# Experts placed by load on the chip, the last four with 64 token slots and the two halves in one stationary block

## What was changed

The routing sorts the experts by their number of tokens (ties by index). Keys, gates and the place where an expert's weights begin in HBM are permuted with one-hot products on VectorE, and SyncE reads that place from a register for each expert. The first four places keep the form of before. The last four ("small") have 64 slots: the stationary block of 128 columns holds 64 tokens' high half and the same 64 tokens' low half, so two products per weight tile (by w high and w low) do for all. The two halves of the output are added by a product with a stacked identity (`fold`), which also transposes. All four small experts are gathered together. The number of passes is two if an expert has more than 128 tokens or if more than four experts have more than 64, else one. The weights of each expert now lie in HBM without being interleaved with the next one's.

```diff
+LARGE_FORM, SMALL = 4, 64
...
+            dve.tensor_tensor(busier, per_place(load), per_expert(load), ALU.is_gt).then_inc(V_.h, V_.one("busier"))
+            dve.tensor_reduce(rank, busier, AX.X, ALU.add).then_inc(V_.h, V_.one("rank"))
+            dve.tensor_tensor(placed, per_place(rank), per_expert(iota), ALU.is_equal).then_inc(V_.h, V_.one("placed"))
+            dve.tensor_tensor(v4(key_placed), both(placed), all_places(key_own), ALU.mult).then_inc(V_.h, V_.one("key_placed"))
+            dve.scalar_tensor_tensor(placed_at, placed, 3.0 * FFE_UNITS, per_place(iota), ALU.mult, ALU.mult)\
+                .then_inc(V_.h, V_.one("placed_at"))
...
+            dve.scalar_tensor_tensor(cnt[:, 2:3], cnt[:, 1:2], (P + 0.5) / (LARGE_FORM + 0.5), cnt[:, 0:1], ALU.mult, ALU.max)\
+                .then_inc(V_.h, V_.one("cnt0"))
...
# SyncE
+                    row = at + (base + q) if i is None else at + i * RING + (base + q)
+                    sp.dma_start(slots[:, n % RING, :], parts[bass.ds(row, 1), :, :].rearrange("a p n -> p (a n)"))\
+                        .then_inc(x_loaded[n % RING].h, 16)
...
# TensorE, product
+                    if small(e):
+                        for j in range(KT // 2):
+                            k = which * (KT // 2) + j
+                            x = small_x[:, k, e - LARGE_FORM, :, :].rearrange("p h s -> p (h s)")
+                            for g, w in enumerate((wh, wl)):
+                                mm = pe.matmul(pair_bank(U), x, w[:, j, :], start=k == 0 and g == 0, stop=k == KT - 1 and g == 1)
+                        mm.then_inc(x_used.h, 1)
+                        return
...
+                def fold(U, i):
+                    e, u = divmod(U, n_units)
+                    pe.wait_ge(tcop.h, e + 1 if u < 6 else min(e + 2, N_EXP))
+                    pe.wait_ge(zc.h, i * 2 + copied_of(U))
+                    for j in range(4):
+                        mm = pe.matmul(turn_bank(U)[:, j * CH:(j + 1) * CH], both_halves[:, j * P:(j + 1) * P], C("eye64"),
+                                       start=True, stop=True)
                     mm.then_inc(ht.h, 1)
...
# TensorE, down
+                        if small(U // n_units):
+                            h = small_halves[:, U % 2, j, :, :].rearrange("p h s -> p (h s)")
+                            pairs = ((h, wh), (h, wl))
...
# TensorE, order of a small unit
+                    if small(U // n_units):
+                        fold(U, i)
+                        if U < N - 1:
+                            product(U + 1, n, i, 0)
+                            product(U + 1, n + 1, i, 1)
+                        down(U, n + 2 if U < N - 1 else n, i, times)
+                        return
...
# ScalarE
+                def small_body(U, i, times):
+                    act.wait_ge(x_used.h, i * RING + pair_of(U))
+                    act.activation(both_halves, pair_bank(U), ACT.Copy).then_inc(zc.h, 1)
+                    split(3 * U + 3, i)
+                    act.wait_ge(ht.h, i * 2 + (U + 1))
+                    act.activation(gated[:, U % 2, :], turn_bank(U)[:, 0:P], ACT.Silu).then_inc(si.h, 1)
...
+                    split(3 * U + 4, i)
+                    act.wait_ge(hp.h, i * 2 + (U + 1))
+                    act.activation(small_halves[:, U % 2, :, 0, :], v3(small_hid[:, U % 2, :], 2), ACT.Copy).then_inc(hh.h, 1)
+                    split(3 * U + 5, i)
...
# VectorE
+                def small_body(U, i, times):
+                    split(3 * U + 3, i)
+                    dve.wait_ge(si.h, i * 2 + (U + 1))
+                    dve.tensor_tensor(small_hid[:, U % 2, :], turn_bank(U)[:, P:2 * P], gated[:, U % 2, :], ALU.mult)\
+                        .then_inc(hp.h, 1)
...
+                    dve.wait_ge(hh.h, i * 2 + (U + 1))
+                    dve.tensor_tensor(small_halves[:, U % 2, :, 1, :], v3(small_hid[:, U % 2, :], 2),
+                                      small_halves[:, U % 2, :, 0, :].bitcast(F32), ALU.subtract).then_inc(ac.h, 1)
```

More of the change, by code:

```diff
@@ L2454, in experts @@
         W = lambda: a.take(2 * N_EXP, 2)
-        lg, v1, o1, v2, o2, l2, sel = (W() for _ in range(7))
+        lg, v1, o1, v2, o2, l2, sel, key_own, gate_own = (W() for _ in range(9))
         st = [a.take(2, 2) for _ in range(8)]
-        cnt = a.take(2)
+        cnt = a.take(4)
+        load, rank, begins, crowded = (a.take(N_EXP) for _ in range(4))
+        busier, placed, placed_at = (a.take(N_EXP * N_EXP, N_EXP) for _ in range(3))
+        key_placed, gate_placed = (a.take(2 * N_EXP * N_EXP) for _ in range(2))
         rin, shifted = S("router_loaded"), S("norm_shifted")
@@ L2464, in experts @@
                    [f"{x}1" for x in ("m", "v", "w", "x", "o")] + ["dif", "sel", "one", "inv", "g2", "s0", "s1", "s2",
-                                                                 "tok0", "key0", "key1", "cnt0", "cnt1", "passes", "tok1"])
+                                                                 "tok0", "load", "key0", "busier", "key1", "rank",
+                                                                 "most", "placed", "crowded", "key_placed", "placed_at",
+                                                                 "key", "begins", "crowd", "order", "cnt0", "cnt1",
+                                                                 "gate_placed", "passes", "gate", "tok1"])
         A_ = Steps(S("route_act"), ["t0", "e", "t1"])
@@ L2552, in _ @@
             dve.wait_ge(V_.h, V_.s.m)
-            dve.tensor_tensor(gate, v1, v2, ALU.add).then_inc(V_.h, V_.one("s2"))
+            dve.tensor_tensor(gate_own, v1, v2, ALU.add).then_inc(V_.h, V_.one("s2"))
             def split_tokens(tt):
@@ L2570, in _ @@
-            dve.wait_ge(V_.h, V_.s.m)
-            dve.tensor_copy(passes[:, :], cnt[:, 1:2]).then_inc(V_.h, V_.one("passes"))
+            counts = bank(1)[:, 16:24]
+            per_place = lambda v: v.rearrange("p (o e) -> p o e", o=1).broadcast_to((P, N_EXP, N_EXP))
+            per_expert = lambda v: v.rearrange("p (e o) -> p e o", o=1).broadcast_to((P, N_EXP, N_EXP))
+            both = lambda v: v.rearrange("p (a r) e -> p a r e", a=1).broadcast_to((P, 2, N_EXP, N_EXP))
+            all_places = lambda v: v.rearrange("p t (o e) -> p t o e", o=1).broadcast_to((P, 2, N_EXP, N_EXP))
@@ new lines, in _ @@
+            v4 = lambda v: v.rearrange("p (t r e) -> p t r e", t=2, r=N_EXP)
+            dve.scalar_tensor_tensor(load, counts, float(N_EXP), iota, ALU.mult, ALU.subtract).then_inc(V_.h, V_.one("load"))
+            dve.scalar_tensor_tensor(key_own, v3(bank(1)[:, 0:16], 2), 1.0, sel, ALU.add, ALU.mult)\
+                .then_inc(V_.h, V_.one("key0"))
+            dve.wait_ge(V_.h, V_.at("load"))
+            dve.tensor_tensor(busier, per_place(load), per_expert(load), ALU.is_gt).then_inc(V_.h, V_.one("busier"))
@@ new lines, in _ @@
+            dve.wait_ge(V_.h, V_.at("key0"))
+            dve.tensor_scalar(key_own, key_own, 1.0, None, ALU.subtract).then_inc(V_.h, V_.one("key1"))
+            dve.wait_ge(V_.h, V_.at("busier"))
+            dve.tensor_reduce(rank, busier, AX.X, ALU.add).then_inc(V_.h, V_.one("rank"))
+            dve.tensor_reduce(cnt[:, 0:1], counts, AX.X, ALU.max).then_inc(V_.h, V_.one("most"))
+            dve.wait_ge(V_.h, V_.at("rank"))
+            dve.tensor_tensor(placed, per_place(rank), per_expert(iota), ALU.is_equal).then_inc(V_.h, V_.one("placed"))
@@ new lines, in _ @@
+            dve.tensor_reduce(key, v4(key_placed), AX.X, ALU.add).then_inc(V_.h, V_.one("key"))
+            dve.wait_ge(V_.h, V_.at("placed_at"))
+            dve.tensor_reduce(begins, placed_at, AX.X, ALU.add).then_inc(V_.h, V_.one("begins"))
+            dve.tensor_reduce(cnt[:, 1:2], crowded, AX.X, ALU.add).then_inc(V_.h, V_.one("crowd"))
+            dve.wait_ge(V_.h, V_.at("begins"))
+            dve.tensor_copy(order, begins).then_inc(V_.h, V_.one("order"))
+            dve.wait_ge(V_.h, V_.at("crowd"))
@@ new lines, in _ @@
+            dve.scalar_tensor_tensor(cnt[:, 2:3], cnt[:, 1:2], (P + 0.5) / (LARGE_FORM + 0.5), cnt[:, 0:1], ALU.mult, ALU.max)\
+                .then_inc(V_.h, V_.one("cnt0"))
+            dve.wait_ge(V_.h, V_.at("cnt0"))
+            dve.tensor_scalar(cnt[:, 3:4], cnt[:, 2:3], P + 0.5, 1.0, ALU.is_gt, ALU.add).then_inc(V_.h, V_.one("cnt1"))
+            dve.tensor_tensor(v4(gate_placed), both(placed), all_places(gate_own), ALU.mult)\
+                .then_inc(V_.h, V_.one("gate_placed"))
+            dve.wait_ge(V_.h, V_.at("cnt1"))
@@ L2572, in _ @@
+            dve.tensor_copy(passes[:, :], cnt[:, 3:4]).then_inc(V_.h, V_.one("passes"))
+            dve.wait_ge(V_.h, V_.at("gate_placed"))
+            dve.tensor_reduce(gate, v4(gate_placed), AX.X, ALU.add).then_inc(V_.h, V_.one("gate"))
             split_tokens(1)
-        routed, passes_made, tokens_split = V_.h, V_.at("passes"), V_.at("tok1")
```

(117 more changed lines are left out.)

27 lines of the change are left out of this document (12 added, 15 removed).

## What the kernel has to compute

```python
logits = (xt @ router).astype(jnp.float32)
top_logit, top_e = lax.top_k(logits, TOP_K)      # TOP_K = 2 of 8 experts
gates = jax.nn.softmax(top_logit, axis=-1)
...
xl = xl + g2 * _moe_swiglu(hl, moe_router[j], moe_w_gate[j], moe_w_up[j], moe_w_down[j])
```

## Where the time went without the edit

| what | value |
|---|---|
| median of 3 runs | 2841.38 us (2839.22 to 2843.99) |
| span of the profiled execution | 2832.6 us |
| PE busy | 2693.5 us (95%) |
| DVE busy | 1943.2 us (69%) |
| ACT busy | 1476.1 us (52%) |
| DMA over the span | 581.79 MB, mean 205 GB/s |
| chain of waits: PE L2710, PE L2736 | 22%, 11% of the span |
| weight part loads (ring<-parts) | 539 of 1024 KB, 4.8 us from issue to landing |
| unit of the experts | 3 parts = 3.15 MB; 112 units |

### Its profile

One profiled execution on the slowest core, in us unless ns is written; L12 is line 12 of the kernel. 1 busy time (PEld: TensorE's weight loads), 2 busy tenths in 40 slices (PEclk: granted clock), 3 DMA queues, 4 the chain that ended last, 5 costly groups with the idle time before them and its releaser, 6 DMA issues.

```text
span 2832.6 us, 50425 instructions
## 1 busy us (share of the span) xinstructions
PE 2693.5 (95%) x21334; PEld 2274.1 (80%) x21334; DVE 1943.2 (69%) x2308; ACT 1476.1 (52%) x1755; POOL 101.7 (4%) x74
## 2 busy tenths in 40 slices
PE   7998898999999978799999999999999899989999
PEld 5875776888768768778888888888888779988999
DVE  4456865222454667588898989889898666666766
ACT  4354243222333533377777777777777455454544
POOL 1100000000012000110000000000000000000000
PEclk9998999999999999899999999999999999999999
DMA  9424002222234230099999999999998334542453
GB/s 377 186 75 194 34 2 89 91 103 90 98 122 167 80 153 4 15 361 367 344 368 344 362 350 352 366 344 368 357 360 327 153 120 179 193 153 99 166 183 119
DMA packets 81947, 581.79 MB, mean 205 GB/s; under 512 B 9288, under 2 KB 11088, under 8 KB 11856
## 3 DMA queue, kind: packets, MB, share of 16 engines
q1 hardware_dynamic: 78480, 571.48, 53.5%
q10 hardware_dynamic: 3264, 7.33, 0.7%
HBM read 577.73 MB, written 1.05 MB: 204 GB/s over the span
## 4 chain that ended last, share of the span: by engine, by line
PE 85%; DVE 8%; ACT 2%; issue 2%; PEld 1%; PEldq 0%; POOL 0%; DMA 0%; POOLq 0%; ACTq 0%; DVEq 0%; SPq 0%
PE banks L2710 22%; PE banks L2736 11%; PE banks L3101 9%; PE banks L1259 9%; PE banks L1039 8%; PE banks L1285 4%; PE banks L1073 4%; PE banks L1716 3%; PE banks L3465 2%; PE banks L2279 1%; PEld banks L859 1%; DVE ring_split L311 1%; PE banks L2720 1%; PE banks L529 1%; PE banks L3137 1%
## 5 line engine op out<-in xcount | busy, mean ns | idle before, releaser
L2919 DVE TENSOR_TENSOR ring_split<-ring,arena_split 128x2048 fp32r<-128x2048 f32 x336 | 769.5, 2292 | 113.9 <-ACT arena_split L2830 105.3
L2830 ACT ACTIVATE arena_split<-ring 128x2048 fp32r<-128x2048 f32 x336 | 644.5, 1919 | 55.0 <-PE banks L2736 51.4
L311 DVE TENSOR_TENSOR ring_split<-ring,arena_split 128x2048 fp32r<-128x2048 f32 x139 | 327.8, 2359 | 307.0 <-ACT arena_split L305 307.0
L305 ACT ACTIVATE arena_split<-ring 128x2048 fp32r<-128x2048 f32 x141 | 268.9, 1908 | 87.0 <-PE banks L1259 74.0
L2710 PE MATMUL banks<-arena_split,mix_split 128*128 128x512 f32 x896 | 303.8, 401 | 0.0
L2710 PE MATMUL banks<-arena_split 128*128 128x512 f32 x896 | 299.8, 397 | 3.6 <-DVE ring_split L2919 3.0
L2736 PE MATMUL banks<-arena_split 128*128 128x512 f32 x896 | 297.2, 392 | 1.0 <-DVE arena_split L2949 1.0
L2736 PEld LDWEIGHTS banks<-arena_split 128*128 128x128 f32 x896 | 168.2, 188 | 43.1 <-issue 4.4
L2710 PEld LDWEIGHTS banks<-arena_split 128*128 128x128 f32 x896 | 168.3, 188 | 39.3 <-DVE ring_split L2919 3.7
L1039 PE MATMUL banks<-mix_split,ring_split 128*128 128x256 f32 x704 | 199.1, 283 | 0.0
L1039 PE MATMUL banks<-h_split,arena_split 128*128 128x256 f32 x704 | 197.6, 281 | 0.0
(11 more groups left out here) (444 smaller groups left out, 5396.5 us busy)
## 6 DMA issues: line engine op xcount, KB each, us to landing
ring<-parts SPq DMA_DIRECT2D x539, 1024.0 KB, 4.8
arena<-bias ACTq DMA_DIRECT2D x2, 2048.0 KB, 8.9
x_buf<-xt SPq DMA_DIRECT2D x2, 1024.0 KB, 6.5
arena<-parts SPq DMA_DIRECT2D x2, 1024.0 KB, 17.3
constants<-con SPq DMA_DIRECT2D x1, 1824.0 KB, 15.6
out<-x_buf ACTq DMA_DIRECT2D x4, 256.0 KB, 2.2
arena<-lora ACTq DMA_DIRECT2D x2, 256.0 KB, 5.1
arena<-gate ACTq DMA_DIRECT2D x2, 256.0 KB, 5.5
```

Source lines behind the costliest of these rows:

```text
L305: act.activation(high[:, m % depth, :], slots[:, n % RING, :], ACT.Copy).then_inc(w_high.h, w_high.one(times))
L311: dve.tensor_tensor(low_slots[:, n % RING, :], slots[:, n % RING, :], high[:, m % high.shape[1], :].bitcast(F32), ALU.subtract).then_inc(w ...
L2830: act.activation(high[:, m % 3, :], slots[:, m % RING, :], ACT.Copy).then_inc(wh_ok.h, 1)
L2919: dve.tensor_tensor(low_slots[:, m % RING, :], slots[:, m % RING, :], high[:, m % 3, :].bitcast(F32), ALU.subtract).then_inc(wl_ok.h, 1)
```

## Forecast, written ahead of the run

The weight stream was to replace TensorE as the limit in the last four experts: 22 us gained there, some 7 from scatters and gathers, about 2 in the tail, about 3 lost in routing; -28 us gives 2813 us, range 2796 to 2832.

## Measured

Faster: a run takes 0.58% less time than it did.

The changed kernel took 2818.61 us (median of 5 runs, 2817.92 to 2827.15) against 2839.22 us for the kernel before (median of 5 runs, 2833.95 to 2843.99): ratio 0.9942, 95% interval 0.9929 to 0.9954. It is faster by 0.6%, some 16 us by the ratio. One pass was made over the experts, as before. The profiled executions differ by the same amount, 2816.1 us of span against 2832.6 us.

What follows compares the result with a forecast made beforehand.

Steps and rivals of the forecast that it cites:

- TensorE stops setting the pace: In the last four experts' 56 units, 12 of 36 products go, about 2.8 us; TensorE then needs some 6.3 us a unit.
- The limit passes to the weight stream, and 0.4 us a unit are kept: Last four experts: weight loads at 378 GB/s, 8.32 us a unit, become the limit; 56 x 0.4 = 22 us gained.
- Scatters and gathers vanish under the stream, -7 us: In the last four experts, scatters and gathers that TensorE paid for on top hide under weight loads, some 7 us gained.
- The tail, -2 us: The tail was claimed to lose about 2 us.
- The routing, +3 us: In the routing, on which everything waits, some 14 more short VectorE steps at 0.2 us each cost about 3 us.
- Two passes: If more than four experts have over 64 tokens, all experts run twice: about 950 us more, some 3770 us.
- The danger of a lower clock: TensorE, now idle at times, might be granted a lower clock; called a smaller danger, given no size or chance.

## Review

### Why the prediction was right in its total and wrong in its parts

The prediction was 2813 us, from a sum of -28 us; measured were 2818.6 us, and about -16 us by the ratio. An expert is 14 units. In the last four experts the length of a unit is read as the distance between two Silus on ScalarE, 55 steps in all. The first five steps of an expert are called closing steps, since the results of the expert before are scattered and added to x there; the other 35 are called later steps.

**The main cause of the outcome.** The 35 later steps gained 35.1 us, 1.0 us each, because TensorE had a third fewer products to make: a plain one took 8.5 to 8.6 us before and 7.65 us after, and some 4 us more are a gather that two of these experts no longer need. The 20 closing steps lost 17.2 us of it, 16 of them because TensorE ran at the lower of its two clocks: ten steps with a granted clock of 0.84 took 10.5 to 10.7 us, and steps with the same work at 1.00 took 8.95 to 9.15 us. The kernel before had a clock of 1.00 through all of these experts. Taking products away left TensorE with idle stretches of 1.9 us ahead of the down product in these steps, and the lower clock then fell on just the part of TensorE's work that everybody waits for. That the clock cost the 16 us is measured; that the idle stretches brought it on is argued from where it appears.

**TensorE stops setting the pace: right.** Before, it was busy without a gap in the last four experts. Afterwards it was busy for 59.7 of 69.4 us in nine later units, 6.6 us a unit against the 6.3 us that were forecast. VectorE was at 63.2 us, 7.0 a unit (7.4 forecast), ScalarE at 57.8 us, 6.4 a unit (7 forecast).

**The limit passes to the weight stream, and 0.4 us a unit are kept: this step failed.** It scaled the 363 GB/s of the kernel before, at a DMA share of 0.96, to a full share and got 378 GB/s and 8.3 us a unit. The later units ran at 7.65 us, six of them with 418 GB/s, and no engine waited for a load. The step took a DMA share of 0.96 for 96% of what the stream can do; but the share is the time that packets are under way, and the stretch from 20 to 60 us of the kernel before, which the prediction cited, carried 401 GB/s at 0.98. By that figure 0.8 us a unit would have been kept, and the sum did not use it. What held the unit at 7.65 us was a ring of dependent steps, each waiting for the one before: Silu and high split on ScalarE, low split and the low half of the hidden values on VectorE, down product and fold on TensorE, and the next Silu. Adding up each engine's own work, as the prediction did, can't see it: the sums were 6.6, 7.0 and 6.4 us, and the unit took 7.65 us. That the ring and not the stream sets 7.65 us is read from the waits and from loads that landed 0.5 to 1.5 us before they were read (six in a row); the stream is close behind, and no run took either away.

**Scatters and gathers vanish under the stream, -7 us: right for the gathers, wrong for the scatters.** They were taken for work that fits into TensorE's new idle time. The gathers did go, some 4 us. But the scatter (0.48 us at full clock) stands in program order between the down product and the fold, and the addition to x puts off the low half of the hidden values by 0.79 us, so both lengthen the ring. A closing step takes 8.96 us at full clock against 8.95 us before: no gain at all.

**The tail, -2 us: right in direction.** From the last Silu of the experts to what follows them the kernel took 9.3 us before and 5.8 us after, -3.4 us. The step from the last large unit to the first small one was in no term; it took 11.4 us against 8.5 us, +2.9 us.

**The routing, +3 us: right in size, for other reasons in part.** From the first routing step to the first product the changed kernel took 20.73 us against 17.59 us, +3.14 us. Fourteen steps at 0.2 us were to make this up. VectorE's extra steps ran 0.13 us apart, since many don't wait for the one before, and put off its count of passes by only 1.6 us. The first load was issued 9.54 us after the first routing step against 7.23 us, +2.31 us, and then took 5.7 us to land instead of 4.8 us; the first product waits for what is made from it.

**Two passes: did not happen.** The experts ran once. The danger of a lower clock was named, and called the smaller one, without a price. It was the term that mattered: worth 16 us, as much as the whole measured gain.

So two errors worked against each other: the later units came out 0.6 us shorter each than the 8.3 us of the forecast, and the closing ones 0.7 to 2.3 us longer. That the total fell near 2813 us is in good part luck.

The Trainium skill ("TensorE: Matmul & The Clock Gate", Part 1) gives TensorE two clocks, 1.2 and 2.4 GHz, and a product of 512 columns every 426.7 ns at the lower and 215.7 ns at the upper. The trace agrees with the first (0.43 us) and not with the second: it shows 0.23 us, and the measured figure is the one to use here. The Trainium skill (the same page, "HAM oscillation — how this bites in real kernels") tells of waits for a DMA in a loop, longer ones than the 1.9 us here, that bring the lower clock back in each turn; here it came back in half of the closing steps.

### What to carry to other kernels

When work is taken off the engine that sets the pace, don't stop at the next engine's sum of work: follow one unit around through the orders of all engines and add up the steps that wait for each other. What stands in program order inside that ring (here a scatter, an addition, a split ahead of the step that is waited for) costs its full time, even on an engine with idle time to spare. And an engine made less busy may also be given a lower clock: look at the granted clock in the stretches where it now waits, and at what work comes right behind the wait.

### What the runs showed of the hardware that was not expected

TensorE fell to half its clock in steps in which it was idle only once, and briefly. In the step from 1968.9 to 1979.5 us it was busy 8.72 of 10.6 us, and idle for 1.88 us. The lower level came in the middle of the down product behind that idle stretch and lasted into the fold behind it. The same kind of step did not always bring it on: with 1.89 us of idle time ahead of it at 1994 us, and with 2.07 us at 2082 us, the down product ran at the full clock. The later units, with 1.0 to 1.1 us of idle time in 7.65, never showed it.

A 1 MB load took 7.3 us to land at 402 GB/s (median, 2007 to 2076 us of the changed kernel), against 5.0 us at 353 GB/s (1700 to 1800 us of the kernel before), with nobody waiting for either: the six slots of the ring hid the difference.
